# First four weight columns of every FFN for the first 512 tokens, then the rest; constants in two parts; a refitted ordering clock

## What was changed

The FFN is rewritten so that its first four columns (the size of the ring) are run for the first 512 tokens, then for the second 512 and the samples; the remaining columns are as before. In the first FFN of all, the norm of the second 512 tokens waits for the last leading matmul. The triggers of the first two weight transfers are earlier pieces of x. The constants are loaded in two transfers: identity and ones (256 columns) first, the 610 others once the second 512 tokens have landed. The ordering clock has new estimates for DVE, for the issue of a GpSimd transfer and for the transfer rate; these change no instruction, only the order.

```diff
-                dma_free[0] = max(dma_free[0], t + dur + 1.0) + nbytes / 230e3
+                dma_free[0] = max(dma_free[0], t + dur + 1.0) + nbytes / 250e3
...
-B_ID, B_LE, B_GE, B_ONE, B_RM, B_SM, B_MN, B_MS, B_HI, B_END = 0, 128, 256, 384, 512, 640, 736, 832, 864, 866
+B_ID, B_ONE, B_LE, B_GE, B_RM, B_SM, B_MN, B_MS, B_HI, B_END = 0, 128, 256, 384, 512, 640, 736, 832, 864, 866
...
-        S.op(DVE, ..., dur=dur or 0.08 + fsz(out) * 1.042e-3)
+        S.op(DVE, ..., dur=dur or 0.14 + fsz(out) * 1.2e-3)        # in all DVE helpers
...
-        S.op(eng, ..., dur=(1.0 if eng == PL else 0.08), dma=sem, nbytes=nbytes)
+        S.op(eng, ..., dur=(0.55 if eng == PL else 0.08), dma=sem, nbytes=nbytes)
...
-            early = (xk(0, 0, [2]), xk(0, 0, [7]), xk(0, 512, [3]), xk(0, 512, [7]))[ctr["wf"]]
+            early = (xk(0, 0, [1]), xk(0, 0, [5]), xk(0, 512, [3]), xk(0, 512, [7]))[ctr["wf"]]
...
-    dma(PL, CB[:], cbd[:, :], [], [K("CB")], "cb", 128 * B_END * 4)
+    dma(PL, CB[:, 0:256], cbd[:, 0:256], [], [K("C0")], "cb", 128 * 256 * 4)
...
+    dma(PL, CB[:, 256:B_END], cbd[:, 256:B_END], xk(0, 512), [K("CB")], "cb2", 128 * 610 * 4)
...
-    def norm(p, c0, n, gcol, dst, dkey, sq, sqk, b):
+    def norm(p, c0, n, gcol, dst, dkey, sq, sqk, b, after=()):
...
-                [K(sqk), K("CB")], [K("ps", b)], mmt(1, w * nc_))
+                [K(sqk), K("C0")] + list(after), [K("ps", b)], mmt(1, w * nc_))
...
+        def tile(jj, w_, c0, n, banks=None):       # one column for one token group: 16 matmuls
+            ...                                    # (none if banks are given), tanh, two DVE products
+        def by_feature(ws):                        # the leading columns, one feature tile at a time
+            ...
+                S.op(PE, fn, [w_[1] for w_ in ws] + [K("hT", c0, kt)], [K("ps", b_) for b_ in bs_] + [K("lead")], dur=mmt(n, len(bs_)))
+        def norms(which, after=()):
+            S.rank = -1
+            for (c0, n) in which:
+                norm(p, c0, n, gcol, hT[:, :, c0:c0 + n], K("hT", c0), sqF, "sqF", bank("n"), after)
+            S.rank = rank
+        norms(subs[0:1])
+        if not lead:
+            norms(subs[1:])
         for part, (j0, nj, wout) in enumerate(((0, KA, wfo0), (KA, KB_, wfo1))):
+            first = 0
+            if part == 0:
+                first = NWF
+                ws = [load_w("wf", wfi[li, j], 2048) for j in range(first)]
+                bs_ = []
+                if lead:
+                    bs_ = by_feature(ws[0:lead])
+                    norms(subs[1:], [K("lead")])
+                for j in range(first):
+                    tile(j, ws[j], subs[0][0], subs[0][1], bs_[2 * j:2 * j + 2])
+                for j in range(first):
+                    for (c0, n) in subs[1:]:
+                        tile(j, ws[j], c0, n)
+            for jj in range(first, nj):
+                w_ = load_w("wf", wfi[li, j0 + jj], 2048)
                 for (c0, n) in subs:
+                    tile(jj, w_, c0, n)
```

More of the change, by code:

```diff
@@ L467, in v_tt @@
     def v_tt(out, a, b, op, reads, writes, dur=None):
-        S.op(DVE, lambda e: e.tensor_tensor(out=out, in0=R(a), in1=R(b), op=op), reads, writes, dur=dur or 0.08 + fsz(out) * 1.042e-3)
+        S.op(DVE, lambda e: e.tensor_tensor(out=out, in0=R(a), in1=R(b), op=op), reads, writes, dur=dur or 0.14 + fsz(out) * 1.2e-3)
     def v_stt(out, a, s, b, o0, o1, reads, writes):
         S.op(DVE, lambda e: e.scalar_tensor_tensor(out=out, in0=R(a), scalar=s, in1=R(b), op0=o0, op1=o1), reads, writes,
-             dur=0.08 + fsz(out) * 1.042e-3)
+             dur=0.14 + fsz(out) * 1.2e-3)
     def v_ts(out, a, s1, s2, o0, o1, reads, writes):
         if s2 is None:
-            S.op(DVE, lambda e: e.tensor_scalar(out=out, in0=R(a), scalar1=s1, scalar2=None, op0=o0), reads, writes, dur=0.08 + fsz(out) * 1.042e-3)
+            S.op(DVE, lambda e: e.tensor_scalar(out=out, in0=R(a), scalar1=s1, scalar2=None, op0=o0), reads, writes, dur=0.14 + fsz(out) * 1.2e-3)
         else:
-            S.op(DVE, lambda e: e.tensor_scalar(out=out, in0=R(a), scalar1=s1, scalar2=s2, op0=o0, op1=o1), reads, writes, dur=0.08 + fsz(out) * 1.042e-3)
+            S.op(DVE, lambda e: e.tensor_scalar(out=out, in0=R(a), scalar1=s1, scalar2=s2, op0=o0, op1=o1), reads, writes, dur=0.14 + fsz(out) * 1.2e-3)
     def v_copy(out, in_, reads, writes):
-        S.op(DVE, lambda e: e.tensor_copy(out=out, in_=R(in_)), reads, writes, dur=0.08 + fsz(out) * 1.042e-3)
+        S.op(DVE, lambda e: e.tensor_copy(out=out, in_=R(in_)), reads, writes, dur=0.14 + fsz(out) * 1.2e-3)
     def dma(eng, out, in_, reads, writes, sem, nbytes):
-        S.op(eng, lambda e: e.dma_start(out=out, in_=in_), reads, writes, dur=(1.0 if eng == PL else 0.08), dma=sem, nbytes=nbytes)
+        S.op(eng, lambda e: e.dma_start(out=out, in_=in_), reads, writes, dur=(0.55 if eng == PL else 0.08), dma=sem, nbytes=nbytes)
     MUL, ADD, SUB = ALU.mult, ALU.add, ALU.subtract
@@ L557, in spread @@
                                   identb[0:rows, 0:rows], q == 0))
-        mml(items, [k, K("CB")], [K("ps", b)], mmt(rows, len(items) // nh) + (0.2 if nh > 1 else 0))
+        mml(items, [k, K("C0")], [K("ps", b)], mmt(rows, len(items) // nh) + (0.2 if nh > 1 else 0))
     def hks(b):
         return [K(b, z) for z in range(8)]
-    def norm(p, c0, n, gcol, dst, dkey, sq, sqk, b):
+    def norm(p, c0, n, gcol, dst, dkey, sq, sqk, b, after=()):
         x = xv(p, c0, n)
@@ L581, in ffn @@
         gcol = (l * 3 + (0 if f == 0 else 2)) * 8
-        rank = S.rank
[L583 to L586, removed]
-        for part, (j0, nj, wout) in enumerate(((0, KA, wfo0), (KA, KB_, wfo1))):
[L588 to L605, removed]
-                for (c0, n) in subs:
[L607 to L625, removed]
@@ new lines, in tile @@
+        def tile(jj, w_, c0, n, banks=None):
+            wv, wk = w_
+            v = w8(wv, 8, 256)
+            hk = [K("hT", c0, z) for z in range(8)]
+            if banks:
+                bg, bu = banks
+                pg, pu = PSV(bg)[:, 0:n], PSV(bu)[:, 0:n]
+            elif n == 512:
+                bg, bu = bank("f"), bank("f")
+                pg, pu = PSV(bg)[:, 0:n], PSV(bu)[:, 0:n]
+            else:
+                bg = bu = bank("f")
+                pg, pu = PSV(bg)[:, 0:n], PSV(bg)[:, 64:64 + n]
+            if not banks:
+                mm(pg, [(v[:, kt, 0:128], hT[:, kt, c0:c0 + n]) for kt in range(8)], [wk] + hk, [K("ps", bg)])
+                mm(pu, [(v[:, kt, 128:256], hT[:, kt, c0:c0 + n]) for kt in range(8)], [wk] + hk, [K("ps", bu)])
+            s = ctr["th"] % 2
+            ctr["th"] += 1
+            tv, tk = th[:, s, 0:n], K("th", s)
+            a_act(tv, pg, AF.Tanh, [K("ps", bg)], [tk], scale=0.5)
+            v_stt(tv, tv, 1.0, pg, ADD, MUL, [K("ps", bg)], [tk])
+            v_tt(act[:, jj, c0:c0 + n], tv, pu, MUL, [tk, K("ps", bu)], [K("act", jj, c0)])
@@ new lines, in by_feature, with fn @@
+        def by_feature(ws):
+            c0, n = subs[0]
+            bs_ = [bank("f") for _ in range(2 * len(ws))]
+            for kt in range(8):
+                def fn(e, kt=kt):
+                    ins = None
+                    for q, b_ in enumerate(bs_):
+                        ins = e.matmul(R(PSV(b_)[:, 0:n]), lhsT=w8(ws[q // 2][0], 8, 256)[:, kt, (q % 2) * 128:(q % 2) * 128 + 128],
+                                       rhs=hT[:, kt, c0:c0 + n], start=(kt == 0), stop=(kt == 7), skip_group_check=True)
+                    return ins
+                S.op(PE, fn, [w_[1] for w_ in ws] + [K("hT", c0, kt)], [K("ps", b_) for b_ in bs_] + [K("lead")], dur=mmt(n, len(bs_)))
+            return bs_
@@ L717, in gla_gates @@
                 S.op(DVE, (lambda e, q=q, o=o: e.tensor_tensor_scan(out=Bb[:, q, o:o + w], data0=mask, data1=Aa[:, q, o:o + w], initial=0.0, op0=MUL, op1=ADD)),
-                     [K(AB, q), K("CF")], [K(BB, q)], dur=0.1 + w * 0.0022)
+                     [K(AB, q), K("CF")], [K(BB, q)], dur=0.14 + w * 0.0022)
         a_act(Aa[:, :, :], Bb[:, :, :], AF.Exp, bb, ab, scale=-1.0 / 16)
@@ L745, in ft @@
             return ins
-        S.op(PE, ft, [K(kdB), K("CB")], [K("ps", bt)], dur=mmt(128, ntt) + 0.1)
+        S.op(PE, ft, [K(kdB), K("C0")], [K("ps", bt)], dur=mmt(128, ntt) + 0.1)
         a_copy(kt_[0:ntok, :, :], pv[0:ntok, 0:ntt, :], [K("ps", bt)], [K(ktB)])
@@ L825, in gla_core @@
                 items.append((PSV(bs)[0:ntok, tt:tt + 1], sqo[:, half, tt * 128:tt * 128 + ntok], one1, tt == 0 and half == 0))
-        mml(items, [K(sqB, 0), K(sqB, 1), K("CB")], [K("ps", bs)], mmt(1, len(items)))
+        mml(items, [K(sqB, 0), K(sqB, 1), K("C0")], [K("ps", bs)], mmt(1, len(items)))
         X["rs"] = (bs, rsqrt_small(PSV(bs)[0:ntok, 0:ntt], bs, ntok, ntt, 1.0 / 256))
@@ L1016, in values @@
                         items.append((pD[hp * 64:hp * 64 + 64, jh, :], CB[:, B_ONE:B_ONE + 64], P[:, bi, j, :], False))
```

(6 more changed lines are left out.)

## The program it belongs to

```python
def swiglu_ffn(x, w_in, w_out):
    g, u = jnp.split(x @ w_in, 2, axis=-1)          # w_in 1024 x 5376, w_out 2688 x 1024
    return (jax.nn.silu(g) * u) @ w_out
...
for layer in range(2):
    x = x + 0.5 * swiglu_ffn(rmsnorm(x, gains[layer, 0]), w_in[layer, 0], w_out[layer, 0])
    h = rmsnorm(x, gains[layer, 1])
    # layer 0: gated linear attention; layer 1: dilated window attention over shared K/V
    x = x + mixer(h)
    x = x + 0.5 * swiglu_ffn(rmsnorm(x, gains[layer, 2]), w_in[layer, 1], w_out[layer, 1])
    # after layer 0: k, v = proj(rmsnorm(x)), k normed per head and rotated, read by layer 1
```

## Baseline

| | before |
|---|---|
| time, median of 3 runs (lowest, highest) | 2452.51 us (2449.34, 2635.13) |
| profiled execution: its own time | 2450.33 us |
| profiled execution: span of the slowest core | 2448.8 us |
| PE busy | 2339.9 us (96%) |
| DVE busy | 1392.1 us (57%) |
| ACT busy | 620.9 us (25%) |
| granted PE clock, cores | 0.991 to 0.994 |
| chain that ended last | PE 83%, issue 7%, DVE 6%, DMA 2%, ACT 2% |
| PE busy in 0-25, 25-50, 50-75 us | 2.42, 14.98, 21.06 us |
| PE busy in 75-100, 100-125, 125-150 us | 24.41, 24.83, 24.83 us |

### One profiled run, no edit

How to read it: one execution, slowest core, us unless ns; L and a number is a source line. 1 busy time by engine, 2 the same in 40 slices (tenths; PEclk the granted TensorE clock), 3 DMA queues, 4 the chain that set the end, 5 groups by cost and what they waited for, 6 DMA issues and landing times.

```text
span 2448.8 us, 45909 instructions; the slowest of 8 cores (2440.7 to 2448.8 us)
## 1 busy us (share of the span) xinstructions
PE 2339.9 (96%) x16455; PEld 1185.9 (48%) x16754; DVE 1392.1 (57%) x3520; ACT 620.9 (25%) x1124; POOL 228.2 (9%) x431
## 2 busy tenths in 40 slices
PE   4999999999979999999999999999999999999999
PEld 2444455545445455454445544444454454544444
DVE  4434656556566556467346734587665867654333
ACT  2201243233234233123012301233231332311010
POOL 0010000101100110100100100001111001000000
PEclk9999999999989999999999999999999999999999
DMA  5663455664635466545544644436865435356445
GB/s 114 139 106 60 81 102 102 112 106 79 104 61 94 78 105 113 88 88 98 96 69 78 121 76 68 79 63 103 130 108 93 72 65 93 59 100 115 66 78 115
DMA packets 79071, 225.11 MB, mean 92 GB/s; under 512 B 10704, under 2 KB 16640, under 8 KB 77952
## 3 DMA queue, kind: packets, MB, share of 16 engines
q0 software_dynamic: 63152, 191.70, 48.6%
q1 hardware_dynamic: 15696, 30.47, 3.9%
HBM read 398.40 MB, written 15.40 MB: 169 GB/s over the span
## 4 chain that ended last, share of the span: by engine, by line
PE 83%; issue 7%; DVE 6%; DMA 2%; ACT 2%; DVEq 0%; SPq 0%; ACTq 0%
PE ps L444 77%; PE ps L453 6%; DMA xT<-xp 2%; DVE sm L471 1%; DVE mix L471 1%; ACT mix L461 1%; DVE sm L468 1%; DVE mix L468 1%; DVE hT L471 0%; DVE sm L478 0%; DVEq L307 0%; DVE th L471 0%; ACT L461 0%; DVE act L468 0%; DVE mix L717 0%
## 5 line engine op out<-in xcount | busy, mean ns | idle before, releaser
L444 PE MATMUL ps<-hT,wF 128*128 128x512 bf16 (+1 forms) x6513 | 1218.6, 339 | 20.7 <-DVE hT L471 6.1
L444 PEld LDWEIGHTS ps<-hT,wF 128*128 128x128 bf16 x6688 | 547.8, 98 | 612.5 <-issue 24.6
L444 PE MATMUL ps<-act,wF 128*128 128x512 bf16 (+1 forms) x3274 | 607.2, 338 | 10.4 <-DVE act L468 3.7
L461 ACT ACTIVATE th<-ps 128x512 f32<-128x512 f32 (+1 forms) x420 | 210.1, 516 | 988.4 <-PE ps L444 923.6
L471 DVE SCALAR_TENSOR_TENSOR th<-th,ps 128x512 f32<-128x512 f32 (+1 forms) x420 | 240.2, 585 | 359.5 <-ACT th L461 358.5
L444 PEld LDWEIGHTS ps<-act,wF 128*128 128x128 bf16 x3360 | 274.4, 97 | 303.8 <-issue 5.8
L471 DVE SCALAR_TENSOR_TENSOR xT<-ps,xT 128x512 f32<-128x512 f32 x256 | 176.1, 689 | 261.0 <-PE ps L444 258.8
L444 PE MATMUL ps<-mix,wM 128*128 128x512 bf16 (+2 forms) x1536 | 292.9, 340 | 10.9 <-DVE mix L471 9.0
L468 DVE TENSOR_TENSOR act<-th,ps 128x512 bf16<-128x512 f32 (+1 forms) x420 | 244.4, 585 | 87.6 <-PE ps L444 75.8
L444 PEld LDWEIGHTS ps<-mix,wM 128*128 128x128 bf16 (+1 forms) x1560 | 128.2, 97 | 151.4 <-issue 16.9
L484 POOL DMA_DIRECT2D wF<-wfi x168 | 88.9, 529 | 998.8 <-PE ps L444 868.2
(11 more groups left out here) (74 smaller groups left out, 1129.6 us busy)
## 6 DMA issues: line engine op xcount, KB each, us to landing
wF<-wfi POOLq DMA_DIRECT2D x168, 512.0 KB, 6.4
wF<-wfo POOLq DMA_DIRECT2D x64, 352.0 KB, 5.2
wF<-wfo POOLq DMA_DIRECT2D x64, 320.0 KB, 4.7
wM<-wgqk POOLq DMA_DIRECT2D x16, 512.0 KB, 6.3
wM<-wgv POOLq DMA_DIRECT2D x16, 512.0 KB, 7.2
wM<-wgr POOLq DMA_DIRECT2D x16, 512.0 KB, 6.3
wM<-wgo POOLq DMA_DIRECT2D x16, 512.0 KB, 6.6
y_p<-xT SPq DMA_DIRECT2D x32, 256.0 KB, 5.4
```

Source lines behind the costliest of these rows:

```text
L444: ins = e.matmul(R(out), lhsT=l, rhs=r, start=(start and i == 0), stop=(i == len(pairs) - 1))
L461: S.op(ACT, lambda e: e.activation(out=out, in_=R(in_), func=func, scale=scale, bias=bias), reads, writes, dur=0.19 + fsz(out) * 0.834e-3)
```

## A guess before measuring

PE was taken as busy 96% of the span, so gains come only where it idles: 11 us in the opening, perhaps 3 from spreads, at most 1 to 2 from constants. Predicted 2438 us, range 2424 to 2451.

## Timing with the edit

New time over old: 0.9914, so faster.

| | before | after |
|---|---|---|
| time, median of 5 runs (lowest, highest) | 2451.16 us (2449.34, 2635.13) | 2431.22 us (2429.85, 2579.58) |
| profiled execution: its own time | 2450.33 us | 2431.60 us |
| span of the slowest core | 2448.8 us (core 4) | 2429.9 us (core 3) |
| spans of all cores | 2440.7 to 2448.8 us | 2421.4 to 2429.9 us |
| granted PE clock, cores | 0.991 to 0.994 | 0.987 to 0.991 |

The ratio of the times is 0.9914, 95% interval 0.9889 to 0.9939: 20 us less. The time is inside the forecast range, close to the forecast 2438 us. Where it comes from is another matter.

The account below looks back on a forecast made before the run.

Parts of the forecast that it names:

- The new clock places those spreads better, perhaps 3 us.: Norms of the other FFNs: the new ordering estimates place the spreads on PE better, gaining perhaps 3 us.
- The row of 17.9 us in 23 waits: Profile row of PE's waits for the norms' small vectors: 17.9 us in 23 waits, a third in the opening.
- I put the opening's gain at 11 us.: Opening: 32.79 less about 23 for the start, plus 3 for the lead's breaks, less 2 waiting for weights: 11 us.
- columns 2 and 3 would cover the second norm: Opening: columns 2 and 3 of the first 512 tokens, about 7 us of matmuls, cover the second norm.
- Columns first in the other FFNs: Other FFNs: PE seldom starves, all waits for hT are 6.1 us; no separate gain was given for columns first.
- no weight transfer would bring a new wait: Columns-first pass: weight transfers have 14 us of PE work ahead of them, so no new wait is expected.
- The constants: Opening: the constants' smaller first part saves at most 1 to 2 us, as the x pieces follow close behind.
- The rival: Refitted clock reorders all engines; 15 to 20 us of new waits in both attentions, about 2457 us; no separate chance.
- 11 + 3 us: Forecast gains: 11 us from the opening and perhaps 3 us from better placed spreads in the other FFNs.

## Afterwards

### Why the prediction's number was right and its reasons were not

The main cause of the 20 us is the refit of the ordering clock, above all of its DVE durations, to what the trace shows. With the new estimates alone the kernel took 2435.5 us against 2451.0, with the DVE part alone 2433.3 us (one execution), and with all the rest of the change under the old clock 2447.5 us.

- **How it works.** Every norm has a chain of 14 small DVE operations between the sums of squares and the spread, the matmuls on PE that bring the norm's small vectors (smb) to all partitions. The trace of the kernel before has 3.66 us for it (16.49 to 20.15 us on core 0), each operation 0.16 to 0.17 us and begun some 0.27 us after the one before:

```profile
16.49 0.16 DVE L478 TENSOR_SCALAR sm<-ps 128x4 f32<-128x4 f32 x1 [12.97 <-PE ps L453]
...
19.99 0.16 DVE L468 TENSOR_TENSOR smb<-sm,smb 128x4 bf16<-128x4 f32 x1
```

  The old estimate is 14 x (0.08 + 4 x 0.001042 + 0.12) = 2.86 us, the new one 14 x (0.14 + 4 x 0.0012 + 0.12) = 3.71 us. So the fixed order had the spread on PE 0.8 us too early after every norm, and PE, which takes its work in order, stood for it: 17.5 us in 23 waits on core 0, of which 6.4 us in 3 are in the opening and 11.1 us in 20 behind it. After the change it is 5.9 us in 3, all in the opening. With the new estimates alone the 11.1 us behind the opening became 4.7, with their DVE part alone 1.0. The rest of their gain lies mostly in PE's waits for other results of DVE: PE's idle time on core 0 went from 87.1 to 71.2 us with the new estimates alone, 7.1 of these 16 us in the waits for smb, 5.7 in those of the transposes in the gated linear attention (7.3 to 1.6) and 3.1 in those for act (3.7 to 0.6). That the estimates did this is shown; that the chain's did more of it than those of the large operations is not, as no run changed them apart. The Trainium skill, page "VectorE: DVE Perf Modes", section "The TRN2 errata — SBUF-src ops pay a fixed extra latency per instruction", has it that DVE operations that read SBUF are slower than specified by a fixed cost for each, not by a factor. The rows agree in so far as the time is no multiple of the size: a TENSOR_TENSOR in float32 takes 0.16 us for 4 elements and 0.69 us for 512.
- **"The new clock places those spreads better, perhaps 3 us."** The mechanism was right, the size was not: with the new estimates alone 7 us went from the waits for the spreads' vectors and 16 us in all. The row of 17.9 us in 23 waits was read, and a third of it rightly put into the opening; but the other two thirds were forecast to stay for the greater part, where the sum of estimates against the chain in the timeline would have shown that most of them vanish; the waits for other DVE work had no term in the forecast.
- **"I put the opening's gain at 11 us."** This step failed. The two leading columns, no longer behind the second 512 tokens' norm, were to start near 23 us in place of 32.79, and columns 2 and 3 of the first 512 tokens were to cover that norm. The lead did start at 23.66 us and end near 33. That columns 2 and 3 would cover the second norm was wrong: their 7 us of matmuls are less than a norm that has been moved behind the lead. It takes from 33.24 to 53.84 us, 20.6 us from its first sum of squares to its last tile (four squares on ACT and PE in turn, the chain, eight tiles at 0.84 us), and PE stood 7.2 us. Against the kernel before, core 0 was 24 matmuls ahead at 46 us and level at 80 and at 180 us. With the new clock and the new opening but without columns first elsewhere the kernel took 2435.6 us, as with the new clock alone. With the wait for the lead taken away the kernel took 2431.2 us as well: the order kept the squares behind 20 leading matmuls, the second norm came 3 us earlier on core 0, and the stand was 4.1 us with a new one of 2.1 ahead of it.
- **The clock.** In the stand the granted clock of PE fell to 1.2 GHz, 0.75 of full speed from 46 to 80 us on core 4, 0.85 on core 0 (before 0.90 on both). The cores that came out slowest, 3, 4 and 7 with 2427.3 to 2429.9 us, are those whose clock was at 1.2 GHz for part of column 2 as well, ahead of that stand (0.79 of full speed from 32 to 40 us on core 4, 1.00 on core 0); the others took 2421.4 to 2424.6. The slowest core is the metric, so this part of the gain is not seen in it. The Trainium skill, page "TensorE: Matmul & The Clock Gate", section "Part 1: The HAM clock gate", says that the clock is low by default and activity releases it. The trace agrees in so far as both falls followed stands of PE, of 2.1 and of 7.2 us; but core 0 had the same stand of 2.1 us and no fall behind it.
- **Columns first in the other FFNs** was forecast without a gain of its own. It is worth about 4 us on the slowest core (2435.6 against 2431.2 us), 6 us in the mean of the eight (2430.2 against 2424.0), where an FFN's second norm meets one of the attention: PE has 40 matmuls of the first 512 tokens to do between them. That no weight transfer would bring a new wait held; PE's only wait for one on core 3 is the 4.0 us ahead of the lead.
- **The constants** in two parts: at most 1 to 2 us were forecast. The first sums of squares came 2 us sooner (8.21 in place of 10.33 us on core 0), but the spread behind the fourth only 0.2 us in the mean of the eight cores, from 0.9 sooner to 0.6 later, as the later pieces of x came when they came. Cores 3 and 4, whose timelines are shown, were 0.9 and 0.7 sooner.
- **The rival** (new waits in the attention stages, 2457 us) did not come.

So 11 + 3 us were forecast and 0 + 16 + 4 measured, and it was luck that two errors of opposite sign met near 2438 us.

### What to carry to other kernels

Where a program's order is fixed ahead by estimated durations, compare those estimates with the trace for chains of small operations first: an estimate 0.8 us too short for a chain of 14 operations went with 11 us of waits, 20 of them, on an engine that was busy 96% of the time. A stage that is moved behind another to let it start earlier has to be followed to its own end: count what work is left to cover it, and compare the work done at two or three later times, not only the start. Count the gain of a change in each core's trace, as one core with a lower clock hides what the others won.

### What the runs showed of the hardware that was not expected

The granted clock in the opening differs between cores that run the same program: on core 4 it was 0.96 up to 46 us and 0.75 from 46 to 80, on core 0 1.00 and 0.85, with the same idle stretch of 7.2 us on both. At 180 us cores 3, 4 and 7 had 964 to 971 weight loads done, the other five 985 to 997. It is not this opening that brings it: with the new estimates alone it was cores 1 and 2 (969 loads) against 988 to 998. In four executions of the changed kernel the slowest core had 2428.3 to 2429.9 us and the fastest 2419.9 to 2421.4, and it was not always the same core.
